# Shifting the query and key projections, the norms and two PSUM banks within the attention loop of a two-layer encoder kernel

### Which function is being tuned?

```python
for l in range(DEPTH):                     # DEPTH = 2
    h = rmsnorm(x, norm_mix_g[l])
    proj = h @ w_in[l]
    h_q, h_kv, k_pe, h_sg = ...            # 256, 128, 32, 1024 columns
    # latent attention, per head:
    q = (rmsnorm(h_q, q_norm_g) @ w_uq)    # 8 heads x 96
    kv = (rmsnorm(h_kv, kv_norm_g) @ w_ukv)
    s = q_nope @ k_nope.T + rope(q_pe) @ rope(k_pe).T
    o_mla = softmax(s * 96 ** -0.5) @ v
    # spatial gating:
    u, v = split(gelu(h_sg))
    v = layernorm(v, ln_g, ln_b)
    mixed = einsum('hij,bcjhd->bcihd', w_s, v) + b_s
    o_sg = u * mixed
    o = concat(rmsnorm(o_mla, g1), rmsnorm(o_sg, g2))
    x = x + o @ w_out[l]
    ...                                    # memory attention, gated MLP
```

### Which lines change?

In the attention loop, q_proj of head h + 2 moves on TensorE from step (h - 1, 3) to (h, 0), and k_proj from (h, 1) to (h, 2). The parts of ScalarE and VectorE that read them move one step later too. `attended` of VectorE, which scales the output of a head, moves from step 3 of one head to step 0 of the next. The layer norm of the gating starts one step later and takes every second step; the statistics of the gated product take one step each, and the root and the scaling that follow start later. The gated transposes use banks 4 and 2 instead of 4 and 5, and the output projection takes its four banks in another order, with other waits.

```diff
 
 STAT_STEPS = ((0, 1), (0, 2), (0, 3), (1, 0))
 ROOT_STEP = (1, 1)
-NORM_STEPS = ((1, 1), (1, 2), (2, 1), (2, 2))
-SPLIT_STEPS = ((1, 2), (1, 3), (2, 2), (2, 3))
+NORM_STEPS = ((1, 2), (2, 0), (2, 2), (3, 0))
+SPLIT_STEPS = ((1, 3), (2, 1), (2, 3), (3, 1))
 
 MIX_STEPS = ((3, 2), (3, 3), (4, 2), (4, 3))
 
-GATED_STEPS = ((5, 0), (5, 1), (5, 1), (5, 2))
-GATED_ROOT = (5, 3)
-SCALED_STEPS = {(6, 0): (0,), (6, 1): (1,), (6, 2): (2,), (6, 3): (3,)}
-
-SQUARE_STEPS = ((4, 3), (5, 3), (7, 1))
-ADD_STEPS = ((6, 1), (7, 2))
+GATED_STEPS = ((5, 0), (5, 1), (5, 2), (5, 3))
+GATED_ROOT = (6, 0)
+SCALED_STEPS = {(6, 1): (0,), (6, 2): (1, 2), (6, 3): (3,)}
+
+SQUARE_STEPS = ((4, 3), (5, 3), (7, 2))
+ADD_STEPS = ((6, 1), (7, 3))
 
 
 class Signal:
@@ -186,7 +186,7 @@
         ps = [ctx.enter_context(nc.psum_tensor(f"ps{i}", [P, SEQ], F32)) for i in range(8)]
         BM = (0, 1, 2, 3)
         BA, BB = (0, 1, 2, 3), (4, 5, 6, 7)
-        BS, BT, BO = (6, 7, 5), (4, 5), (6, 7, 4, 5)
+        BS, BT, BO = (6, 7, 5), (4, 2), (5, 6, 7, 4)
         B_PV = 3
 
 
@@ -373,12 +373,14 @@
                 for b in range(B_V + AHEAD, B_V + 7):
                     low(b)
                 for h in range(HEADS):
-                    if h % 2 == 1:
+                    if h % 2 == 1 and h != 3:
                         low(B_V + 7 + h // 2)
                     if h + 2 < HEADS:
                         query_low(h + 2)
-                    for g in {1: (0,), 2: (1, 2, 3)}.get(h, ()):
+                    for g in {1: (0,), 2: (1, 2), 3: (3,)}.get(h, ()):
                         gate_low(g)
+                    if h == 3:
+                        low(B_V + 7 + h // 2)
                 lows(B_OUT + 3, B_MO + AHEAD - (B_OUT + 3))
 
                 def mprobs(i):
@@ -618,13 +620,13 @@
                     turned_hi(i)
                     if t == 0 and h == 0:
                         ahead(B_HEAD[1])
-                    if t == 0 and h + 2 < HEADS:
+                    if t == 1 and h + 2 < HEADS:
                         q_part(h + 2)
                     if (h, t) in SQUARE_STEPS:
                         square_output(SQUARE_STEPS.index((h, t)))
                     if t == 1 and h >= 1:
                         copy_sums(h - 1)
-                    if t == 1 and h + 2 < HEADS:
+                    if t == 2 and h + 2 < HEADS:
                         k_part(h + 2)
                     if t == 2 and h in (2, 4, 6):
                         ahead(B_V + 4 + h // 2)
@@ -1075,12 +1077,14 @@
                     h, t = divmod(i, TT)
                     if i + 4 < HEADS * TT:
                         amax(i + 4)
-                    if t == 0 and h + 2 < HEADS:
+                    if t == 1 and h + 2 < HEADS:
                         q_part(h + 2)
-                    if t == 2 and h + 2 < HEADS:
+                    if t == 3 and h + 2 < HEADS:
                         k_part(h + 2)
-                    if t == 3 and h >= 1:
-                        attended(h - 1)
+                    if t == 0 and h >= 2:
+                        attended(h - 2)
+                    if (h, t) == (HEADS - 1, 3):
+                        attended(HEADS - 2)
                     turned_lo(i)
                     if t == 2:
                         recip_sums(h)
@@ -1105,11 +1109,10 @@
 
                     if (h, t) in MIX_STEPS:
                         gated_heads(MIX_STEPS.index((h, t)))
-                    for c in range(TT):
-                        if (h, t) == GATED_STEPS[c]:
-                            if c == 0:
-                                need(gated, SG_HEADS)
-                            statistics(u, c)
+                    if (h, t) in GATED_STEPS:
+                        if (h, t) == GATED_STEPS[0]:
+                            need(gated, SG_HEADS)
+                        statistics(u, GATED_STEPS.index((h, t)))
                     if (h, t) == GATED_STEPS[-1]:
                         link(dve.tensor_tensor(sm_t, mv[:, :, 0], mv[:, :, 0], ALU.mult))
                         dve.scalar_tensor_tensor(out=sm_v, in0=sm_t, scalar=EPS, in1=mv[:, :, 1], op0=ALU.add,
@@ -1525,7 +1528,7 @@
                         need(sg_normed, 4)
                         need(kl_done, HEADS)
                     elif f == 1:
-                        need(exp_done, HEADS * TT - 2)
+                        need(rsum_done, HEADS - 1)
                     else:
                         need(sgl_done, f - 1)
                     for t in range(TT):
@@ -1542,7 +1545,7 @@
                     wh, wl = halves(b, 512)
                     for j in js:
                         if k == 4:
-                            need(*((exp_done, HEADS * TT) if j < 2 else (sgl_done, j + 1)))
+                            need(*((exp_done, HEADS * TT) if j < 3 else (sgl_done, 3)))
                         c = slice(P * j, P * j + P)
                         last = product3(ps[BO[j]][:, :], wh[:, k % 2, c], wl[:, k % 2, c], h_hi[:, k, :], h_lo[:, k, :],
                                         k == 4, k == 3)
@@ -1566,16 +1569,14 @@
                     if i + 4 < HEADS * TT:
                         scores(i + 4)
                     turn(i)
+                    if t == 0 and h + 2 < HEADS:
+                        q_proj(h + 2)
                     if t == 0 and h >= 1:
                         spread_sums(h - 1)
-                    if i == 0:
-                        q_proj(2)
                     if t in (1, 2) and h >= 1:
                         attend(h - 1, range(2 * t - 2, 2 * t))
-                    if t == 1 and h + 2 < HEADS:
+                    if t == 2 and h + 2 < HEADS:
                         k_proj(h + 2)
-                    if t == 3 and h + 3 < HEADS:
-                        q_proj(h + 3)
                     if (h, t) in MIX_STEPS:
                         mix(MIX_STEPS.index((h, t)))
                     if h == HEADS - 1:
```

### What did one profiled run look like?

One profiled execution on the slowest core, in us unless ns is written; L12 is line 12 of the kernel. 1 busy time (PEld: TensorE's weight loads), 2 busy tenths in 40 slices (PEclk: granted clock), 3 DMA queues, 4 the chain that ended last, 5 costly groups with the idle time before them and its releaser, 6 DMA issues.

```text
span 1507.5 us, 19452 instructions
## 1 busy us (share of the span) xinstructions
PE 1459.9 (97%) x6870; PEld 1197.4 (79%) x6870; DVE 765.2 (51%) x1170; ACT 687.0 (46%) x1090; POOL 656.5 (44%) x317
## 2 busy tenths in 40 slices
PE   8999899999999999999999899999999999999995
PEld 6676679888888888888878676888888888888884
DVE  7738779443364430445164786781526544024534
ACT  5567746344353431344355765552534444124431
POOL 4343237643344544353544322584343454435440
PEclk9999999999999999999999999999999999999998
DMA  5320124511233333222423102353031332323221
GB/s 202 98 84 15 43 86 152 167 58 56 70 98 112 100 105 94 92 90 80 127 85 98 56 29 70 114 185 107 29 98 57 112 111 82 114 85 104 77 84 56
DMA packets 39033, 138.76 MB, mean 92 GB/s; under 512 B 4848, under 2 KB 5104, under 8 KB 38704
## 3 DMA queue, kind: packets, MB, share of 16 engines
q1 hardware_dynamic: 37584, 134.24, 28.8%
q10 hardware_dynamic: 1376, 3.52, 0.7%
HBM read 135.64 MB, written 2.10 MB: 91 GB/s over the span
## 4 chain that ended last, share of the span: by engine, by line
PE 73%; issue 10%; DVE 9%; POOL 4%; ACT 3%; DMA 1%; SPq 0%; POOLq 0%; DVEq 0%; ACTq 0%
PE ps L1324 24%; PE ps L1326 24%; PE ps L1325 24%; POOL w_lo L347 4%; DVE small L1016 1%; DVE small L1046 1%; DMA x<-xT_d 1%; DVE h_lo L1042 1%; PE ps L1475 1%; DVE arena L1042 1%; DVE work L1101 0%; ACT work L562 0%; DVE work L863 0%; ACT arena L570 0%; ACT w_hi L441 0%
## 5 line engine op out<-in xcount | busy, mean ns | idle before, releaser
L347 POOL TENSOR_TENSOR w_lo<-raw,w_hi 128x1024 fp32r<-128x1024 f32 x248 | 604.5, 2455 | 703.4 <-ACT w_hi L441 703.3
L1324 PE MATMUL ps<-h_hi,w_hi 128*128 128x512 f32 (+1 forms) x1040 | 407.4, 392 | 7.2 <-POOL w_lo L347 4.7
L441 ACT ACTIVATE w_hi<-raw 128x1024 fp32r<-128x1024 f32 x248 | 256.2, 1054 | 326.6 <-PE ps L1326 325.9
L1326 PE MATMUL ps<-h_hi,w_lo 128*128 128x512 f32 (+1 forms) x1040 | 404.4, 389 | 0.0
L1325 PE MATMUL ps<-h_lo,w_hi 128*128 128x512 f32 (+1 forms) x1040 | 404.1, 389 | 0.0
L1324 PE MATMUL ps<-arena,w_hi 128*128 128x512 f32 (+2 forms) x656 | 244.0, 372 | 7.5 <-DVE arena L998 7.5
L1326 PE MATMUL ps<-arena,w_lo 128*128 128x512 f32 (+2 forms) x656 | 241.9, 369 | 0.0
L1325 PE MATMUL ps<-arena,w_hi 128*128 128x512 f32 (+2 forms) x656 | 241.8, 369 | 0.0
L1324 PEld LDWEIGHTS ps<-h_hi,w_hi 128*128 128x128 f32 x1040 | 196.0, 188 | 50.9 <-issue 5.8
L1325 PEld LDWEIGHTS ps<-h_lo,w_hi 128*128 128x128 f32 x1040 | 196.1, 189 | 41.3 <-issue 1.0
L1326 PEld LDWEIGHTS ps<-h_hi,w_lo 128*128 128x128 f32 x1040 | 195.9, 188 | 40.3
(11 more groups left out here) (170 smaller groups left out, 1753.6 us busy)
## 6 DMA issues: line engine op xcount, KB each, us to landing
raw<-blocks_d SPq DMA_DIRECT2D x248, 512.0 KB, 3.6
x<-xT_d SPq DMA_DIRECT2D x4, 512.0 KB, 7.7
work<-memT_d ACTq DMA_DIRECT2D x2, 1024.0 KB, 4.8
outT_d<-work SPq DMA_DIRECT2D x8, 256.0 KB, 2.2
work<-ln_d ACTq DMA_DIRECT2D x2, 512.0 KB, 3.5
par<-par_d ACTq DMA_DIRECT2D x2, 113.5 KB, 5.6
work<-pos_d ACTq DMA_DIRECT2D x1, 128.0 KB, 3.6
mix_g<-par_d SPq DMA_DIRECT2D x1, 4.0 KB, 1.7
```

Source lines behind the costliest of these rows:

```text
L347: gp.tensor_tensor(w_lo[:, b % SPLIT, :], raw[:, b % RAW, :], w_hi[:, b % SPLIT, :].bitcast(F32), ALU.subtract).then_inc(lo_done.sem, 1)
L441: act.activation(w_hi[:, b % SPLIT, :], raw[:, r, :], ACT.Copy).then_inc(hi_done.sem, 1)
L1324: pe.matmul(out, a_hi, b_hi, start=first, stop=False)
L1326: return pe.matmul(out, a_lo, b_hi, start=False, stop=last)
```

### How long did it take before?

| | us |
|---|---|
| median of 3 runs | 1509.3 |
| lowest, highest | 1509.11, 1513.14 |
| profiled execution, its time | 1509.3 |
| span of the trace | 1507.5 |
| TensorE busy | 1459.9 (97%) |
| VectorE busy | 765.2 (51%) |
| ScalarE busy | 687.0 (46%) |
| GpSimd busy | 656.5 (44%) |

### What was expected?

The prediction took TensorE to set the end in the attention loop, with VectorE close. Per layer, 5.6 us of new waits against 5.1 us removed led to a forecast of 1509.5 us, range 1503.5 to 1515.

### Faster or slower?

The changed kernel takes 1526.3 us (median of 6 runs, 1520.18 to 1528.43) against 1509.76 us (6 runs, 1509.11 to 1513.14). That ratio is taken over all fast executions (of the changed kernel 14, from 1517.6 to 1528.53 us; one slow one of 2105.82 us, at a mean granted clock of 0.65, is left out) and so is not the quotient of these two medians, which is 1.011. The profiled execution took 1528.53 us; its trace spans 1526.7 us.

The account below looks back on a forecast made before the run.

Parts of the forecast that it names:

- Where the change acts: The eight-head attention loop, about 100 to 190 us in layer 0 and again in layer 1.
- only TensorE's waits can be won or lost: In the attention loop all arithmetic stays, so only TensorE's waiting for VectorE and ScalarE can change; TensorE busy 18.15 of 20 us.
- the waits before q_proj go: In layer 0, TensorE's waits of 1.53, 1.69 and 0.57 us for a late k_part vanish, as q_proj runs a step later.
- waits for k_part before the scores of a later head: New TensorE waits before the next step's scores: about 1.2 us in heads 0, 1, 2, some 2 us in head 5.
- The one after head 5: New TensorE wait for k_part in head 5, put at some 2 us per layer.
- the size of the wait in head 0: From k_proj, scores, minimum, k_part and hand-overs take 2.5 us; the light step takes 1.3 us; TensorE waits about 1.2 us.
- The sum: TensorE's waits per layer in the attention loop: 5.6 us new against 5.1 us removed.
- spreading norms and statistics relieves VectorE: In the attention loop, spreading the first norm steps and the doubled statistics step relieves VectorE's bursts; no separate size given.
- The wait of 1.34 us behind the doubled statistics: TensorE's wait before a transpose in layer 0, 1.34 us, counted among the 5.1 us removed per layer.
- the bank swap is worth little: The last bank swap gives a few tenths at most, since the gated transposes still wait for ScalarE's scaling.

### Why was the prediction wrong?

The forecast was 1509.5 us, no change, with a range up to 1515 us; measured were 1526.3 us against 1509.8 us, with a ratio of 1.0093 over more executions of both.

**The main cause.** The change makes the keys of a head one step later: TensorE's k_proj in step 2, VectorE's low half of k in step 3, and the scores that need them open the next step. VectorE is behind there, TensorE waits, and its clock falls behind the wait. With k's projection and parts put back a step in the changed kernel, and with them the parts that read q out of the same bank, the kernel took 1514.5 us against 1512.8 us, a ratio of 1.0011 instead of 1.0093; the attention loop of layer 0 took 84.6 us instead of 92.3, against 84.2 before the change. With nothing but the two projections moved in the kernel before, it took 1536.5 us against 1512.7 us.

**Where the change acts: right. That only TensorE's waits can be won or lost: wrong.** In the two profiled executions the loops give 8.1 and 8.2 us, and between them both kernels take 651.32 us. But of the 8.1 us of layer 0 TensorE's busy time makes up more than its idle time: it rose from 75.95 to 80.75 us with the same instructions.

**That the waits before q_proj go and waits for k_part before the scores of a later head come at the end of heads 0, 1, 2 and 5: right.** They are there in the trace: 3.45, 1.89, 1.48 and 1.01 us, and 0.21 us each after heads 3 and 4, which the gating's matmuls cover. The forecast had three of 1.2 us and one of 2 us, 5.6 us in all; measured were 8.25 us. The one after head 5 was put at 2 us and came out at half of that.

**The step that failed first: the size of the wait in head 0.** The sum assumed that VectorE is ready when k_proj ends, and that only one minimum and k_part follow: 2.5 us from k_proj to the end of k_part, of which TensorE's next step, light since q_proj left it, hides 1.3. That step did take 1.3 us. But in head 0 TensorE has no product with v to do and so comes to k_proj early. When k_proj ended, VectorE still had two minima, a low half of the probabilities and two steps of the layer norm's statistics ahead of k_part, and it took 4.7 us to the end of k_part. ScalarE had rounded k by 110.5 us, and k_part began at 113.04. The wait was 3.45 us, almost three times the forecast. An operation moved one step later in a queue that is behind is not late by its own length, but by everything that the queue puts ahead of it. Moving k_part alone one step forward on VectorE brought this wait to 1.11 us, which shows the queue as the cause of most of it, but made VectorE stand 10.5 us for ScalarE and left the kernel at 1523.6 us against 1512.7.

**The step that was missing: the clock.** The sum counted idle time only. All idle time of TensorE in layer 0's loop, by its timeline, rose from 8.16 to 11.55 us, 3.4 of the 8.1 us. Behind the 3.45 us gap the granted clock fell to the lower of its levels, 1.2 instead of 2.4 GHz: it averages 0.57 from 115 to 120 us, and matmuls there start 0.42 us apart instead of 0.23. It fell again after the 1.89 us gap. With extra matmuls in these two gaps, whose results are unused, the clock stayed at 1.00 and the loop took 88.4 us instead of 92.3. So the clock costs 3.9 us a loop, about half of the loss. The remaining 0.8 us (8.1 - 3.4 - 3.9) I have not assigned. The size of the fall differs between executions: of the 14 of the changed kernel that the ratio counts ten took 1526.0 to 1528.5 us at a mean granted clock of 0.984 to 0.987, and four took 1517.6 to 1520.6 us at 0.991 to 0.993, about the 1519.1 us of the kernel with the gaps filled. The Trainium skill, "TensorE: Matmul & The Clock Gate", section "HAM oscillation — how this bites in real kernels", says that a long enough wait between bursts of matmuls (there for transfers) sends TensorE back to the half clock, so that the next burst starts cold. The trace agrees for the gap of 3.45 us, with the clock of 0.57 behind it.

**That spreading norms and statistics relieves VectorE: right in part.** The wait of 1.34 us behind the doubled statistics is gone. With the projections alone moved and the norms left where they were, the wait at the end of head 1 was 3.95 us instead of 1.89, with two norm steps in that head and not one; the whole change took 10 us less than the moved projections alone. That the norms are what saves it is argued from the queue, not tested by itself. But with the projections put back and the rest as changed the kernel took 1514.9 us against 1512.7, a ratio of 1.0013: `attended`, VectorE's scaling of a head's output, a step later, makes TensorE wait 1.16 and 1.89 us, which the forecast left out. They take the place of the old waits (TensorE idles 8.5 us in that loop against 8.3), and the clock of 0.72 around the second makes the loop longer, 86.5 us against 84.2.

**That the bank swap is worth little: not tested by itself.** The gated transposes still wait 1.22 us for ScalarE's scaling, and the second of them now another 1.13 us for a copy by ScalarE (L580) out of the bank that it shares.

### What carries over to other kernels?

Where an operand runs through TensorE, ScalarE and VectorE and back to TensorE, count the slack in what VectorE has still queued when the operand is ready, in the poorest step of the loop and not the average one; here that was head 0, where TensorE has no product with v and VectorE has the statistics. A gap on TensorE must be priced twice: its length, and the half clock that may follow. If a queue in program order is moved to serve one consumer, look at what stands still behind it: forward, the operation blocks; backward, it is late.

### What did the runs show of the hardware that I had not expected?

The granted clock can fall after a gap of under 2 us, and the same gap can leave it alone. In the changed kernel with k's projection and parts put back a step, both layers run the same loop with nearly the same waits, of which the longest is 1.90 us in layer 0 (ends at 172.51) and 1.88 us in layer 1 (ends at 908.31). Windows of 5 us around and after them:

```profile
core 0: us, PE busy (x) PEld busy (x) DVE busy (x) ACT busy (x) POOL busy (x), PEclk, DMA share, GB/s
170.00:175.00 5.00, 3.10 (x19) 2.19 (x18) 4.55 (x13) 4.07 (x11) 0.00 (x0) 1.00 0.00 0
175.00:180.00 5.00, 3.75 (x25) 2.83 (x24) 3.22 (x7) 4.84 (x11) 2.36 (x1) 1.00 0.00 0
905.00:910.00 5.00, 3.12 (x13) 1.74 (x12) 4.57 (x14) 4.07 (x10) 0.00 (x0) 0.83 0.00 0
910.00:915.00 5.00, 5.00 (x24) 3.70 (x23) 3.06 (x7) 3.21 (x7) 0.78 (x1) 0.83 0.00 0
...
```

In layer 0 the clock stays at 1.00 and the loop takes 84.64 us; in layer 1 it is 0.83 for 10 us and the loop takes 86.11 us, with 8.25 and 8.27 us idle. So the fall behind a gap of this length costs 1.5 us here, or does not come. With both projections put back, the gap of 1.89 us at the same place in layer 0 had the clock at 0.72. What decides between them no run here shows. In the profiled execution of the changed kernel, by contrast, the clock fell in both layers around the first gap, 3.45 us in layer 0 and 3.43 us in layer 1.
